# Streamed weights of a hybrid encoder trunk stored in device memory in the order of their 1 MiB transfers

## The chip, the cores and the metric

The kernel runs on one core of a Trainium2 chip. The metric is the device time of one execution in microseconds (us), as the median of several runs; lower is better. All data is float32 in device memory (HBM). The core's on-chip memory has 128 partitions. The core has five engines with instruction streams of their own: TensorE (PE in the profile; PEld is its weight load), VectorE (DVE), ScalarE (ACT), GpSimd (POOL) and SyncE (SP), which here does nothing but issue DMA transfers.

## The reference

Two layers over 256 tokens of width 1024. Each layer has a mixer (an S5 state-space group and a sliding-window attention group side by side) and a channel mixer: a dense SwiGLU in layer 0, a top-2-of-8 expert SwiGLU in layer 1. The norms are modulated by a projection of `c` (six vectors of 1024 a layer, weight `w_ada`).

```python
for l in range(2):
    sh_m, sc_m, g_m, sh_f, sc_f, g_f = split(silu(c) @ w_ada[l] + b_ada[l], 6)
    h = rms_norm(x) * (1 + sc_m) + sh_m
    u, q, k, v = split(h @ w_in[l])                  # 1024 -> 512 + 512 + 128 + 128
    y = concat(rms_norm(s5(u)), rms_norm(attention(q, k, v))) @ w_out[l]
    x = x + g_m * y                                  # s5 ends in a gate by y @ w_glu
    h = rms_norm(x) * (1 + sc_f) + sh_f
    if l == 0: f = (silu(h @ w_gate) * (h @ w_up)) @ w_down          # 1024 -> 2816 -> 1024
    else:      f = sum over each token's 2 experts of 8 of
                   gate * ((silu(h @ w_gate[e]) * (h @ w_up[e])) @ w_down[e])  # 1024 -> 3584 -> 1024
    x = x + g_f * f
out = rms_norm(x)
```

The weights make up nearly all bytes: 48 MiB of `w_ada`, 20 MiB of other mixer weights, 33 MiB of the dense SwiGLU, and 336 MiB of the experts, 42 MiB for each.

## The kernel before

All large weights go through one ring in on-chip memory, `ring`, with `SLOTS` = 7 slots of 8 KiB in each of 128 partitions, so 1 MiB a slot. SP issues the 437 transfers of 1 MiB in one fixed order: 101 from a list `stream` (`w_ada`, `w_in`, `w_glu`, `w_out`, the dense `w_gate`, `w_up`, `w_down`; `load`, L368), and then 42 for each expert (`load_job`, L389), called a job: 28 of gate and up (each 512 rows of a weight by 512 columns) and 14 of down (256 rows by 1024). Before it issues the transfer into a slot, SP waits on a semaphore that says that the slot's last content has been read: for an expert, `e_low`, which DVE counts up.

A slot's semaphore `loaded` tells the readers that the transfer has landed. In the dense and the expert SwiGLU the matrices are split into two parts, for an exact product in three cheaper ones: ACT casts 1024 columns of a slot to `w_hi` (L699, L730, L776), DVE subtracts that from the slot to give `w_lo` (L1057, L1087, L1196), and PE multiplies `w_hi` and `w_lo` with the activations (L1450 to L1454, L1474 to L1476 in the dense part; L1558 to L1560 for gate and up and L1573 to L1575 for down of an expert). A slot makes two such units of twelve 512-column products in all. There are four buffers of `w_hi` and `w_lo` each; `e_free` tells ACT that PE is through with one. The mixers read the slots directly.

Most tokens' rows for an expert are fetched by an indexed DMA from POOL (`gate_f<-x_rows`, L555) while the job before runs, and an expert's output `y_sb` is written by POOL to `products` (L561). In the eighth job (experts are numbered from 0, so that is expert 7) POOL gathers each token's rows from `products` with four indexed DMAs (L568) and combines them with ten elementwise instructions (L575 to L579); the last expert's rows are added at the end by PE.

At the start `prms`, `k_st` (from ACT's queue), `smalls` and `x` (from SP's), and `bcs` (from POOL's, L442) are loaded beside the first weights; POOL and DVE build tables and block matrices meanwhile. PE's first work is the modulation (L1253), whose results ACT copies (L632).

Of the kernel before, what the change touches and what calls it, by code (L numbers as in the profile page):

```python
# [19 lines left out]
P = 128  # L20
D = 1024
KC = D // P
# [3 lines left out]
D_SSM, GROUP, STATE = 512, 16, 64  # L26
UT = D_SSM // P
# [10 lines left out]
FG = F_E // 512  # L38
# [9 lines left out]
SLOTS = 7  # L48
# [22 lines left out]
def build(nc, x, small, prm, bc, cst, w_ada, b_ada, w_in, w_glu, w_out, w_gate, w_up, w_down,  # L71
          moe_gate, moe_up, moe_down, final_g, out):
    with ExitStack() as ctx:
# [3 lines left out]
        def place(name, shape, dt=F32, offset=None):  # L77

            size = 4
            for n in shape[1:]:  # L80
                size *= n
            if offset is None:
                offset = at[0]
                at[0] += (size + 63) // 64 * 64
            return nc.alloc_sbuf_tensor_at(name, shape, dt, offset=offset)
# [7 lines left out]
        ring = place("ring", [P, SLOTS, 2048])  # L93
# [127 lines left out]
        def par(l, name):  # L221
# [10 lines left out]
        loaded = [sem(f"slot{i}_loaded") for i in range(SLOTS)]  # L232
# [8 lines left out]
        projected, proj_out = sem("projected"), sem("proj_out")  # L241
# [5 lines left out]
        glu_psum, glu_sig, ssm_sq, attn_sq, ss_psum = (  # L247
            sem(n) for n in ("glu_psum", "glu_sig", "ssm_sq", "attn_sq", "ss_psum"))
# [8 lines left out]
        e_high, e_low, e_free = sem("e_high"), sem("e_low"), sem("e_free")  # L257
# [21 lines left out]

        stream = []  # L280

        def cols(w, k0, kn, c0, cn):
            return w.rearrange("(k p) n -> p k n", p=P)[:, k0:k0 + kn, c0:c0 + cn]

        MODS = [(0, cg) for cg in range(12)] + [(1, cg) for cg in range(12)]

        def stream_mod(l, cg):
            for half in range(2):  # L290
                stream.append((cols(w_ada[l], 4 * half, 4, 512 * cg, 512), (4, 512),
                               (mod_psum, MODS.index((l, cg)) + 1)))
            at_mod[l, cg] = len(stream) - 2

# [4 lines left out]
        def in_chunk(kind, which):  # L299

            c = {"u": 0, "q": 4, "k": 8, "v": 9}[kind] + (0 if kind == "v" else which)
            return c // 2, P * (c % 2)

        FFN_MODS = MODS[10:]
        GG = FT // 2
# [3 lines left out]
        for l in range(DEPTH):  # L309
            if l == 0:  # L310
                for cg in range(4):
                    stream_mod(0, cg)
            for i in range(5):
                at_in[l, i] = len(stream)
                last = max(n for n, (kind, which) in enumerate(UNITS) if in_chunk(kind, which)[0] == i)
                stream.append((cols(w_in[l], 0, KC, 256 * i, 256), (KC, 256), (projected, 12 * l + last + 1)))
                if l == 0:
                    for cg in ((), (4, 5), (6,), (7,), (8, 9))[i]:
                        stream_mod(0, cg)
            at_glu[l] = len(stream)  # L320
            stream.append((cols(w_glu[l], 0, UT, 0, D_SSM), (UT, D_SSM), (glu_psum, 4 * l + 4)))
            for n in range(4):
                at_out[l, n] = len(stream)
                stream.append((cols(w_out[l], 4 * (n // 2), 4, 512 * (n % 2), 512), (4, 512),
                               (out_psum, 5 * l + (1, 3, 5, 5)[n])))
            if l == 0:
                for g in range(GG):
                    at_gu[g] = len(stream)
                    for i, w in enumerate((w_gate, w_up)):
                        stream.append((cols(w[0], 0, KC, 256 * g, 256), (KC, 256), (e_low, 4 * g + 2 * i + 2)))  # L330
                    if g in GU_MODS:
                        stream_mod(*FFN_MODS[GU_MODS.index(g)])
                for n in range(GG):
                    at_down[n] = len(stream)
                    stream.append((cols(w_down[0], 2 * n, 2, 0, D), (2, D), (e_low, 4 * GG + 2 * n + 2)))
                    if n in DOWN_MODS:
                        stream_mod(*FFN_MODS[len(GU_MODS) + DOWN_MODS.index(n)])
        U0 = 6 * GG
        base = len(stream)

        def slot(n, shape):
            return ring[:, n % SLOTS, :].rearrange("p (a b) -> p a b", a=shape[0])
# [16 lines left out]
        @block.sync  # L359
        def _(sp):  # L360
            sp.dma_start(smalls[:], small).then_inc(c_in, 16)

            def load(n):
                src, shape, _ = stream[n]
                if n >= SLOTS:
                    s, v = stream[n - SLOTS][2]
                    sp.wait_ge(s, v)
                sp.dma_start(slot(n, shape), src).then_inc(loaded[n % SLOTS], 16)  # L368

            for n in range(base):  # L370
                load(n)
                if n == 3:
                    sp.dma_start(xs[:], x[0].rearrange("(t p) d -> p t d", p=P)).then_inc(x_in, 16)

            def load_job(job, expert, first=False):

                def expert_cols(w, k0, kn, c0, cn):
                    return w[bass.ds(expert, 1)].rearrange("a (k p) n -> p (a k) n", p=P)[:, k0:k0 + kn, c0:c0 + cn]
                for k in range(PER_JOB):
                    if k < 4 * FG:  # L380
                        w = (moe_gate, moe_up)[k // 2 % 2][0]
                        src, shape = expert_cols(w, 4 * (k % 2), 4, 512 * (k // 4), 512), (4, 512)
                    else:
                        src, shape = expert_cols(moe_down[0], 2 * (k - 4 * FG), 2, 0, D), (2, D)
                    if first and k < SLOTS:
                        sp.wait_ge(*stream[base + k - SLOTS][2])
                    else:
                        sp.wait_ge(e_low, U0 + UPJ * job + 2 * (k - SLOTS + 1))
                    sp.dma_start(slot(base + k, shape), src).then_inc(loaded[(base + k) % SLOTS], 16)  # L389

            load_job(0, 0, first=True)
            with sp.Fori(1, E) as job:
                load_job(job, job)
            sp.wait_ge(routed, 1)
            more = sp.value_load(over[0:1, 0:1], min_val=0, max_val=1)
            with sp.If(more > 0):
                with sp.Fori(E, JOBS) as job:
                    load_job(job, job - E)
            with sp.Else():
                sp.nop()  # L400
            for t in range(TT):
                sp.wait_ge(normed, 2 * 4 + t + 1)
                sp.dma_start(out[0, P * t:P * t + P, :], xn[:, t, :]).then_inc(stored, 16)
            sp.wait_ge(stored, 16 * TT)
# [1253 lines left out]
```

## Time and profile before

| | |
|---|---|
| Median of 3 runs | 1636.08 us (1635.79 to 1639.28) |
| Profiled execution, its own time | 1635.42 us |
| Its span, first to last instruction | 1633.6 us |
| PE busy | 1499.7 us, 92% |
| DVE busy | 1360.8 us, 83% |
| ACT busy | 934.7 us, 57% |
| POOL busy | 318.7 us, 20% |
| Bytes moved, mean rate | 477.25 MB, 292 GB/s |
| Granted TensorE clock, mean | 0.971 |

The profile was taken of one execution. Its time is 1.8 us longer than its span: the launch and end lie around the span. A wait in the profile is an engine's idle time with the instruction that ended it.

### The profile page before, as it was taken

How to read it: one execution, taken by the hardware profiler on the slowest of the kernel's cores; microseconds unless marked ns; L12 is line 12 of the kernel's file. 1: busy time of each engine (PE TensorE's matmuls, PEld its weight loads, DVE VectorE, ACT ScalarE, POOL GpSimd, SP SyncE). 2: the span in 40 equal slices, each digit the busy share in tenths (PEclk: the TensorE clock that was granted, in tenths of full speed). 3: DMA queues.
4: the chain of work that ended last, by engine and by line, in shares of the span. 5: the costliest groups of instructions: out<-in, count | busy, mean ns of one | idle time of the engine just before them, and what ended most of it. 6: DMA issues, size and time to landing. Idle time of an engine off the chain costs nothing.

```text
span 1633.6 us, 21456 instructions
## 1 busy us (share of the span) xinstructions
PE 1499.7 (92%) x7404; PEld 1200.4 (73%) x7404; DVE 1360.8 (83%) x1464; ACT 934.7 (57%) x1058; POOL 318.7 (20%) x225
## 2 busy tenths in 40 slices
PE   3797979999978796999999999999999999999696
PEld 0676568986766556888888888887887887888485
DVE  7998657644459857999999999999999999999997
ACT  2111243333410114887887887887878878878485
POOL 5377069202037501000000000000000000002600
PEclk9998989999989897999999999999999999999999
DMA  9463458796922024999999999999999999999891
GB/s 358 142 224 128 138 189 288 256 314 230 330 82 78 26 78 157 387 395 344 387 401 346 387 397 347 387 396 348 387 390 353 388 390 348 389 387 355 312 374 76
DMA packets 221173, 477.25 MB, mean 292 GB/s; under 512 B 7840, under 2 KB 40768, under 8 KB 221120
## 3 DMA queue, kind: packets, MB, share of 16 engines
q1 hardware_dynamic: 216336, 460.39, 77.8%
q0 software_dynamic: 4496, 15.75, 2.4%
q8 instruction: 31, 0.51, 0.1%
q10 hardware_dynamic: 288, 0.42, 0.1%
q14 instruction: 22, 0.18, 0.0%
HBM read 469.70 MB, written 6.83 MB: 292 GB/s over the span
## 4 chain that ended last, share of the span: by engine, by line
PE 76%; DVE 16%; issue 3%; ACT 2%; POOL 1%; DMA 1%; DVEq 0%; ACTq 0%; POOLq 0%
PE ps L1558 12%; PE ps L1560 12%; PE ps L1559 12%; PE ps L1573 6%; PE ps L1575 5%; PE ps L1574 5%; PE ps L1383 3%; DVE xn L966 2%; PE ps L1450 2%; PE ps L1454 2%; PE ps L1452 2%; DVE w_lo L1196 2%; PE ps L1253 2%; PE ps L1309 2%; PE ps L1586 1%
## 5 line engine op out<-in xcount | busy, mean ns | idle before, releaser
L1196 DVE TENSOR_TENSOR w_lo<-ring,w_hi 128x1024 fp32r<-128x1024 f32 x672 | 825.0, 1250 | 57.1 <-ACT w_hi L776 24.6
L776 ACT CAST w_hi<-ring 128x1024 fp32r<-128x1024 f32 x672 | 706.3, 1054 | 201.2 <-PE ps L1560 126.4
L1558 PE MATMUL ps<-w_hi,hg_hi 128*128 128x512 f32 x896 | 354.0, 395 | 15.0 <-DVE w_lo L1196 12.9
L1560 PE MATMUL ps<-w_lo,hg_hi 128*128 128x512 f32 x896 | 349.4, 390 | 0.0
L1559 PE MATMUL ps<-w_hi,hg_lo 128*128 128x512 f32 x896 | 349.0, 389 | 0.0
L1558 PEld LDWEIGHTS ps<-w_hi,hg_hi 128*128 128x128 f32 x896 | 168.2, 188 | 53.3 <-DVE w_lo L1196 17.6
L1560 PEld LDWEIGHTS ps<-w_lo,hg_hi 128*128 128x128 f32 x896 | 168.1, 188 | 35.8
L1559 PEld LDWEIGHTS ps<-w_hi,hg_lo 128*128 128x128 f32 x896 | 168.4, 188 | 33.6
L1573 PE MATMUL ps<-w_hi,eT_hi 128*128 128x512 f32 x448 | 178.6, 399 | 5.3 <-DVE w_lo L1196 5.2
L1575 PE MATMUL ps<-w_lo,eT_hi 128*128 128x512 f32 x448 | 174.8, 390 | 0.0
L1574 PE MATMUL ps<-w_hi,eT_lo 128*128 128x512 f32 x448 | 174.5, 390 | 0.0
L561 POOL DMA_DIRECT2D products<-y_sb x8 | 4.5, 560 | 819.1 <-ACT y_sb L767 815.6
L1057 DVE TENSOR_TENSOR w_lo<-ring,w_hi 128x1024 fp32r<-128x1024 f32 x44 | 75.6, 1725 | 53.2 <-ACT w_hi L699 53.2
L1450 PE MATMUL ps<-hT_hi,w_hi 128*128 128x256 f32 x352 | 102.2, 290 | 4.8 <-DVE hT_lo L1066 4.4
L1573 PEld LDWEIGHTS ps<-w_hi,eT_hi 128*128 128x128 f32 x448 | 84.1, 188 | 28.3 <-DVE w_lo L1196 12.1
L1452 PE MATMUL ps<-hT_lo,w_hi 128*128 128x256 f32 x352 | 100.6, 286 | 0.0
L1454 PE MATMUL ps<-hT_hi,w_lo 128*128 128x256 f32 x352 | 100.6, 286 | 0.0
L1575 PEld LDWEIGHTS ps<-w_lo,eT_hi 128*128 128x128 f32 x448 | 84.1, 188 | 18.1
L1574 PEld LDWEIGHTS ps<-w_hi,eT_lo 128*128 128x128 f32 x448 | 84.2, 188 | 16.4
L699 ACT CAST w_hi<-ring 128x1024 fp32r<-128x1024 f32 x44 | 45.9, 1047 | 81.0 <-PE ps L1454 81.0
L1309 PE MATMUL ps<-hT,ring 128*128 128x256 f32 x288 | 69.5, 397 | 10.6 <-DVE hT L868 9.5
L1450 PEld LDWEIGHTS ps<-hT_hi,w_hi 128*128 128x128 f32 x352 | 68.6, 195 | 12.3 <-issue 11.7
(280 smaller groups left out, 1928.9 us busy)
## 6 DMA issues: line engine op xcount, KB each, us to landing
ring<-moe_gate_dram SPq DMA_DIRECT2D x112, 1024.0 KB, 9.4
ring<-moe_up_dram SPq DMA_DIRECT2D x112, 1024.0 KB, 9.2
ring<-moe_down_dram SPq DMA_DIRECT2D x112, 1024.0 KB, 6.5
ring<-w_ada_dram SPq DMA_DIRECT2D x48, 1024.0 KB, 8.0
ring<-w_gate_dram SPq DMA_DIRECT2D x11, 1024.0 KB, 8.1
ring<-w_up_dram SPq DMA_DIRECT2D x11, 1024.0 KB, 5.5
ring<-w_down_dram SPq DMA_DIRECT2D x11, 1024.0 KB, 9.7
ring<-w_in_dram SPq DMA_DIRECT2D x10, 1024.0 KB, 10.0
```

The source lines that it names most:

```text
L776: nc.scalar.copy(w_hi[(U0 + u) % SPLITS][:], ring[:, n % SLOTS, UNIT * (u % 2):UNIT * (u % 2) + UNIT]).then_inc(e_high, 1)
L1196: TTo(w_lo[(U0 + u) % SPLITS][:], ring[:, n % SLOTS, UNIT * (u % 2):UNIT * (u % 2) + UNIT], w_hi[(U0 + u) % SPLITS][:].bitcast(F32), ALU.s ...
L1309: ins = M(ps[:, 7, 0:T], w[:, kc, c0:c0 + P], hT[:, kc, :], start=(i == 0), stop=(i == KC - 1))
L1450: M(o, hi[:, kk, part], hT_hi[:, kc, :], start=(kc == 0 and f == 0), stop=False, skip_group_check=True)
L1452: M(o, hi[:, kk, part], hT_lo[:, kc, :], start=False, stop=False, skip_group_check=True)
L1454: ins = M(o, lo[:, kk, part], hT_hi[:, kc, :], start=False, stop=(kc == KC - 1), skip_group_check=True)
L1558: M(bank, hg_hi[:, kk, :], hi[:, part], start=(kk == 0), stop=False)
L1559: M(bank, hg_lo[:, kk, :], hi[:, part], start=False, stop=False)
L1560: ins = M(bank, hg_hi[:, kk, :], lo[:, part], start=False, stop=(kk == KC - 1))
L1573: M(bank, eT_hi[:, f, :], hi[:, part], start=(f == 0), stop=False)
L1574: M(bank, eT_lo[:, f, :], hi[:, part], start=False, stop=False)
L1575: ins = M(bank, eT_hi[:, f, :], lo[:, part], start=False, stop=(f == FE_T - 1))
```

## The change

No instruction of PE, DVE, ACT or POOL changes. The host function `kernel` now stores every streamed weight so that the 1 MiB of each transfer is one contiguous block, laid out as the slot is: for each of the 128 partitions the 8 KiB of its row of the slot, one after another (`blocks`). The transfers are the same in number, size, order, queue and waits, and each puts the same values at the same places of the slot.

Before, a transfer of `w_ada`, `w_out`, `w_glu` and an expert's gate or up read 4 pieces of 2 KiB for each partition, one of `w_in` and the dense gate or up 8 pieces of 1 KiB, and one of a down weight 2 pieces of 4 KiB. The pieces of neighbouring partitions were a row of the weight apart: 14 KiB for an expert's gate and up, 4 KiB (so without a gap) for a down weight. Now each partition's source is one piece of 8 KiB, directly behind that of the partition before.

```diff
-        def cols(w, k0, kn, c0, cn):
-            return w.rearrange("(k p) n -> p k n", p=P)[:, k0:k0 + kn, c0:c0 + cn]
...
-                stream.append((cols(w_ada[l], 4 * half, 4, 512 * cg, 512), (4, 512),
+                stream.append((w_ada[l, 2 * cg + half], (4, 512),
...
-                stream.append((cols(w_in[l], 0, KC, 256 * i, 256), (KC, 256), (projected, 12 * l + last + 1)))
+                stream.append((w_in[l, i], (KC, 256), (projected, 12 * l + last + 1)))
...
-                sp.dma_start(slot(n, shape), src).then_inc(loaded[n % SLOTS], 16)
+                sp.dma_start(ring[:, n % SLOTS, :], src).then_inc(loaded[n % SLOTS], 16)
...
-                def expert_cols(w, k0, kn, c0, cn):
-                    return w[bass.ds(expert, 1)].rearrange("a (k p) n -> p (a k) n", p=P)[:, k0:k0 + kn, c0:c0 + cn]
                 for k in range(PER_JOB):
                     if k < 4 * FG:
-                        w = (moe_gate, moe_up)[k // 2 % 2][0]
-                        src, shape = expert_cols(w, 4 * (k % 2), 4, 512 * (k // 4), 512), (4, 512)
+                        w, n = (moe_gate, moe_up)[k // 2 % 2], 2 * (k // 4) + k % 2
                     else:
-                        src, shape = expert_cols(moe_down[0], 2 * (k - 4 * FG), 2, 0, D), (2, D)
+                        w, n = moe_down, k - 4 * FG
+                    src = w[bass.ds(expert, 1), n].rearrange("a p n -> p (a n)")
...
-                    sp.dma_start(slot(base + k, shape), src).then_inc(loaded[(base + k) % SLOTS], 16)
+                    sp.dma_start(ring[:, (base + k) % SLOTS, :], src).then_inc(loaded[(base + k) % SLOTS], 16)
...
+    def blocks(w, kn, cn, by_cols):
+        w = np.asarray(w)
+        lead = w.shape[:-2]
+        r = len(lead)
+        w = w.reshape(lead + (w.shape[-2] // (kn * P), kn, P, w.shape[-1] // cn, cn))
+        first, second = (r + 3, r) if by_cols else (r, r + 3)
+        w = w.transpose(tuple(range(r)) + (first, second, r + 2, r + 1, r + 4))
+        return w.reshape(lead + (-1, P, kn * cn))
```

On SP's queue, where layer 1's mixer weights end and the first expert's begin, these rows stand in the program before (line, transfer with the shape of its pieces, the semaphore it waits for):

```order
L368 DMA ring<-w_in_dram 128x8x256 [waits e_low]
L368 DMA ring<-w_glu_dram 128x4x512 [waits e_low]
L368 DMA ring<-w_out_dram 128x4x512 [waits e_low]
L368 DMA ring<-w_out_dram 128x4x512 [waits projected] x3
L389 DMA ring<-moe_gate_dram 128x4x512 [waits projected] x2
L389 DMA ring<-moe_up_dram 128x4x512 [waits glu_psum]
```

And these in the changed program:

```order
L365 DMA ring<-w_in_dram 128x2048 [waits e_low]
L365 DMA ring<-w_glu_dram 128x2048 [waits e_low]
L365 DMA ring<-w_out_dram 128x2048 [waits e_low]
L365 DMA ring<-w_out_dram 128x2048 [waits projected] x3
L384 DMA ring<-moe_gate_dram 128x2048 [waits projected] x2
L384 DMA ring<-moe_up_dram 128x2048 [waits glu_psum]
```

Nothing moved: the same transfers stand in the same order behind the same waits, and only the pieces (4 x 512 or 8 x 256 elements, now 2048 in one) differ. On PE, DVE, ACT and POOL the rows of the two programs differ in their line numbers alone.

## Rows read from the trace of the kernel before

**Rows 1.** The page: the chain of work that ended last, its share by engine.

```profile
PE 76%; DVE 16%; issue 3%; ACT 2%; POOL 1%; DMA 1%; DVEq 0%; ACTq 0%; POOLq 0%
```

**Rows 2.** Windows by stage: busy us of each engine, granted clock, DMA share, GB/s.

```profile
0.00:60.00 60.00, 25.95 (x112) 11.74 (x112) 50.59 (x95) 11.28 (x20) 31.42 (x30) 1.00 0.90 323
60.00:200.00 140.00, 126.42 (x656) 91.94 (x657) 114.79 (x139) 22.25 (x41) 71.66 (x49) 0.96 0.45 150
200.00:460.00 260.00, 243.87 (x1657) 200.76 (x1655) 138.34 (x133) 96.73 (x118) 91.97 (x65) 0.96 0.76 261
460.00:640.00 180.00, 142.15 (x646) 110.69 (x647) 131.04 (x213) 30.74 (x56) 66.57 (x50) 0.84 0.20 68
640.00:1464.63 824.63, 818.61 (x3717) 673.48 (x3716) 773.04 (x745) 662.00 (x703) 19.86 (x18) 1.00 1.01 375
```

**Rows 3.** Windows of the seventh and the eighth expert's job, columns as above.

```profile
1344.82:1464.63 119.81, 119.14 (x541) 98.01 (x540) 112.34 (x109) 96.28 (x102) 2.45 (x2) 1.00 1.01 376
1464.63:1600.39 135.76, 122.14 (x541) 97.34 (x540) 129.44 (x109) 96.31 (x103) 37.19 (x16) 1.00 0.94 342
```

**Rows 4.** Waits over the whole span: who, for whom, us, times, longest.

```profile
SPq L389 <- DVE w_lo L1196: 788.5, 328, 26.4
...
PE ps L1253 <- DMA ring<-w_ada_dram: 19.0, 8, 7.6
...
ACT w_hi L776 <- DMA ring<-moe_up_dram: 0.4, 1, 0.4
ACT w_hi L730 <- DMA ring<-w_down_dram: 0.3, 1, 0.3
```

**Rows 5.** DMA issues: KB each, median us from issue to landing.

```profile
ring<-moe_gate_dram SPq DMA_DIRECT2D x112, 1024.0 KB, 9.4
...
ring<-moe_down_dram SPq DMA_DIRECT2D x112, 1024.0 KB, 6.5
```

**Rows 6.** Windows inside the sixth job: gate and up transfers, then down.

```profile
1270.00:1300.00 30.00, 30.00 (x140) 24.83 (x139) 28.48 (x27) 24.44 (x27) 0.00 (x0) 1.00 1.05 387
1312.00:1336.00 24.00, 24.00 (x112) 19.83 (x111) 22.25 (x22) 19.06 (x21) 0.00 (x0) 1.00 1.01 400
```

**Rows 7.** Timeline of PE's first work and of ACT around it.

```profile
32.58 1.94 PE L1253 MATMUL ps<-ring,c_pad 128*32 128x512 f32 x8 [0.77 <-DMA ring<-w_ada_dram]
...
4.51 0.23 ACT L640 ACTIVATE sv_step<-prms 128x32 f32<-128x32 f32 x1
...
38.34 0.20 ACT L613 ACTIVATE rstd<-rstd 128x1 f32<-128x1 f32 x1 [14.18 <-DVE rstd L822]
```

**Rows 8.** First DMA issues of POOL and ACT: KB, us to landing.

```profile
bcs<-bc_dram POOLq DMA_DIRECT2D x1, 512.0 KB, 7.7
...
prms<-prm_dram ACTq DMA_DIRECT2D x1, 132.0 KB, 2.4
```

**Rows 9.** Timeline of POOL at the start and in the eighth job.

```profile
3.44 0.73 POOL L442 DMA_DIRECT2D bcs<-bc_dram  x1 [1.74 <-DMA prms<-prm_dram]
...
15.06 0.65 POOL L458 TENSOR_TENSOR st_t<-bcs,sv_cr 128x256 f32<-128x256 f32 x1 [9.24 <-DVE sv_t L912]
...
1506.36 1.89 POOL L575 TENSOR_TENSOR acc<-acc,g 128x1024 f32<-128x1024 f32 x1 [8.40 <-DMA xn<-products,row_u]
...
1533.45 3.25 POOL L579 TENSOR_TENSOR xs<-xs,acc 128x1024 f32<-128x1024 f32 x1
```

**Rows 10.** The chain's piece at the eighth job, and windows around it.

```profile
1489.99 15.82 DMA ring<-moe_up_dram
...
1488.00:1506.00 18.00, 18.00 (x83) 14.91 (x82) 16.76 (x15) 14.33 (x16) 4.87 (x4) 1.00 1.04 393
1506.00:1537.00 31.00, 18.95 (x76) 12.86 (x74) 30.89 (x14) 14.65 (x16) 29.87 (x10) 1.00 0.89 320
```

**Rows 11.** Timeline of ACT and DVE in the eighth job.

```profile
1505.91 1.05 ACT L776 CAST w_hi<-ring 128x1024 fp32r<-128x1024 f32 x1 [0.39 <-DMA ring<-moe_up_dram]
...
1512.69 18.44 DVE L1196 TENSOR_TENSOR w_lo<-ring,w_hi 128x1024 fp32r<-128x1024 f32 x6
```

More of the change, by code:

```diff
@@ L320, in build @@
             at_glu[l] = len(stream)
-            stream.append((cols(w_glu[l], 0, UT, 0, D_SSM), (UT, D_SSM), (glu_psum, 4 * l + 4)))
+            stream.append((w_glu[l], (UT, D_SSM), (glu_psum, 4 * l + 4)))
             for n in range(4):
                 at_out[l, n] = len(stream)
-                stream.append((cols(w_out[l], 4 * (n // 2), 4, 512 * (n % 2), 512), (4, 512),
+                stream.append((w_out[l, n], (4, 512),
                                (out_psum, 5 * l + (1, 3, 5, 5)[n])))
@@ L329, in build @@
                     for i, w in enumerate((w_gate, w_up)):
-                        stream.append((cols(w[0], 0, KC, 256 * g, 256), (KC, 256), (e_low, 4 * g + 2 * i + 2)))
+                        stream.append((w[g], (KC, 256), (e_low, 4 * g + 2 * i + 2)))
                     if g in GU_MODS:
@@ L334, in build @@
                     at_down[n] = len(stream)
-                    stream.append((cols(w_down[0], 2 * n, 2, 0, D), (2, D), (e_low, 4 * GG + 2 * n + 2)))
+                    stream.append((w_down[n], (2, D), (e_low, 4 * GG + 2 * n + 2)))
                     if n in DOWN_MODS:
@@ L363, in load @@
             def load(n):
-                src, shape, _ = stream[n]
+                src = stream[n][0]
                 if n >= SLOTS:
@@ L1644 @@
     ], axis=1).astype(np.float32)
+    def blocks(w, kn, cn, by_cols):
[6 more added lines that the diff above has]
+        return w.reshape(lead + (-1, P, kn * cn))
     nc = bacc.Bacc("TRN2", target_bir_lowering=False, num_devices=1)
     arrays, args = {}, []
-    for name, a in (("x", x), ("small", small), ("prm", prm), ("bc", bc), ("cst", cst), ("w_ada", w_ada),
-                    ("b_ada", b_ada), ("w_in", w_in), ("w_glu", ssm_w_glu), ("w_out", w_out),
-                    ("w_gate", ffn_w_gate), ("w_up", ffn_w_up), ("w_down", ffn_w_down), ("moe_gate", moe_w_gate),
-                    ("moe_up", moe_w_up), ("moe_down", moe_w_down), ("final_g", final_norm_g)):
+    for name, a in (("x", x), ("small", small), ("prm", prm), ("bc", bc), ("cst", cst),
+                    ("w_ada", blocks(w_ada, 4, 512, True)), ("b_ada", b_ada), ("w_in", blocks(w_in, KC, 256, True)),
+                    ("w_glu", blocks(ssm_w_glu, UT, D_SSM, True)[:, 0]), ("w_out", blocks(w_out, 4, 512, False)),
+                    ("w_gate", blocks(ffn_w_gate[0], KC, 256, True)), ("w_up", blocks(ffn_w_up[0], KC, 256, True)),
+                    ("w_down", blocks(ffn_w_down[0], 2, D, True)), ("moe_gate", blocks(moe_w_gate[0], 4, 512, True)),
+                    ("moe_up", blocks(moe_w_up[0], 4, 512, True)), ("moe_down", blocks(moe_w_down[0], 2, D, True)),
+                    ("final_g", final_norm_g)):
         arrays[name + "_dram"] = f(a)
```

## The prediction, written before the result

> **What bounds the kernel now.** I read the chain that ended last first, because it says whether transfers set the end at all. They hardly do: PE has 76% of it, DVE 16%, DMA 1% [rows 1]. 1% of 1633.6 us is some 16 us, and I come back to it, since it is a single piece.
>
> Next come the windows by stage. The reader should compare two columns, PE's busy time with the window and the DMA share. From 640 to 1464.63 us PE is busy 818.61 of 824.63 us at full clock, while the DMA engines are busy too, at a share of 1.01 [rows 2]. So two things look full at once, and the question of this change is which one leads. Before 640 us neither is full: in 60 to 200, 200 to 460 and 460 to 640 us the DMA share is 0.45, 0.76 and 0.20 [rows 2].
>
> The waits decide it. SP waited 788.5 us, 328 times, for DVE to release a slot [rows 4]: the ring is full and the transfers wait for their readers. The readers' waits for a weight are, after the start, 0.4 us once in the experts and 0.3 us once in the dense part [rows 4]. PE's own waits for `w_ada` are 19.0 us in 8 pieces, all at the start [rows 4]. The experts' jobs, then, run at PE's pace: 119.81 us for the seventh, with PE busy 119.14 [rows 3].
>
> **The change part by part.**
>
> *The rate of a transfer.* With pieces of 2 KiB a share of 1.05 gave 387 GB/s, with pieces of 4 KiB a share of 1.01 gave 400 GB/s [rows 6], so 369 and 396 GB/s for a share of one. In time per byte that is 2.71 and 2.53 ps; doubling the piece took off 0.18, so a fixed cost by piece would take off half of that again at 8 KiB: 2.44 ps, or 410 GB/s. That is an estimate from two rows. Its bounds are 396 GB/s (nothing more to gain above 4 KiB) and, on the other side, the 369 GB/s of the gate and up pieces (the new layout is as slow as the slowest of these). I take 410.
>
> *The experts' jobs before the eighth.* A job takes 42 MiB, 44.04 MB, in 119.81 us: 367.6 GB/s is asked for. The supply was already above that. From issue to landing a transfer takes 9.4 us (median; 6.5 for a down weight) [rows 5]. It is issued when its slot is free, seven transfers ahead of its use; a transfer is used up in 119.81/42 = 2.85 us, and some six lie between, so it has about 17 us. Margin: 17 minus 9.4, near 8 us. A higher rate makes the margin larger and nothing else; SP will wait longer for DVE. Term: 0. The cover of this zero is PE, and the price if it were gone is in the rivals.
>
> *The eighth job.* It took 135.76 us, 15.95 more than the seventh [rows 3]. The chain puts 15.82 us of this stretch on one transfer of `moe_up`, issued at 1489.99 [rows 10]. It is tempting to book that as the gain of faster transfers. But in 1488 to 1506 us, while that transfer was under way, PE was busy 18.00 of 18.00 us; the loss comes behind it, in 1506 to 1537 us, where PE was busy 18.95 of 31 us, and there the DMA share is 0.89 and DVE is busy 30.89 us [rows 10]. POOL's ten combining instructions run from 1506.36 to 1533.45 + 3.25 = 1536.70 us [rows 9], and six of DVE's `w_lo` took 18.44 us there, 3.07 us each [rows 11], where PE uses up a unit in 1.43 us. It is POOL and DVE that hold each other up, and both have the same instructions after the change. What a transfer cost is the 0.39 us that ACT waited for the landing before the unit at 1505.91 [rows 11]. Bounds: 0 (PE had work) and 0.4 gained. I take 0.4. POOL's start there depends on four indexed transfers, which may land a few us sooner or later; its ten instructions then meet other units of DVE of the same length, and the stretch moves without shrinking. I book 0, and 1 us either way.
>
> *The dense part and layer 1's mixer.* One wait of 0.3 us for `w_down` [rows 4]; between 0 and 0.3 gained, taken as 0. PE, DVE and POOL lead there in turn [rows 1, 2].
>
> *The start.* PE finished the fourth projection at 32.58 + 1.94 = 34.52 us, after waiting for `w_ada` before each piece [rows 7]. A faster ring ends this sooner, but the results are then copied by ACT, which stands behind its norm until DVE comes to it at 38.34 us [rows 7], and DVE is busy 50.59 of the first 60 us with its tables [rows 2]. So 3.8 us of cover on the late side, and no gain on the early side: 0. If the cover were gone, each us of later `w_ada` would be a us of the whole.
>
> *SP's issuing* is the same 437 transfers, and SP waits far longer than it issues: 0.
>
> **The sum.** 1635.42 (the profiled execution: its span 1633.6 and 1.8 around it) minus 0.4 is 1635.0. The median of the runs is 0.66 above the profiled one, so I predict 1635.7 for the median. Differences within 0.2% (3.3 us) can't be told from none here; I forecast "same", and its own range is 1633 to 1639.
>
> **The rivals.**
>
> *Slower: the new layout feeds the ring below the pace of PE.* The place is every expert's job. The point from which it decides is 367.6 GB/s, and the rows leave no great distance: the gate and up pieces ran at 387. If contiguous 8 KiB pieces ran at 360 GB/s, a job would take 44.04/0.360 = 122.3 us, 2.5 more, and eight jobs 20 us: 1656. For it: supply and demand are within a few per cent, and a regular step of 8 KiB between the partitions could fall on the same parts of the memory. Against it: a down weight is nearly this layout already, two contiguous blocks of 512 KiB with a step of 4 KiB, and ran at 400 GB/s [rows 6] and landed in 6.5 us where gate and up, with their step of 14 KiB, took 9.4 [rows 5]. 6 in 100.
>
> The Trainium skill, "DMA: Bandwidth & Descriptors", section "Latency and other measured facts", reports that loads whose rows lie a large power of two apart (512 KiB and more) fell to between 207 and 103 GB/s. The step of 8 KiB lies far below those. Stretched to every power of two, that rule would slow the new layout, and at its 207 GB/s a job would take 213 us, an estimate. But it would have slowed the down weights too, and the trace's 400 GB/s at a step of 4 KiB says that it did not; I go by the trace.
>
> *Slower: the small loads at the start come late.* `prms`, `k_st` and `bcs` share the DMA engines with the first weights, and their pieces now stand in turn with ones four times as long. `prms` landed after 2.4 us [rows 8] and is needed by ACT at 4.51 [rows 7]; issued at about 0.8, it landed near 3.2, so it has 1.3 us. `bcs` was issued at 3.44 and landed at 11.1 [rows 8, 9]; POOL needs it at 15.06, when DVE's scalars are there [rows 9]: 3.9 us. If both took twice as long, `prms` would be 1.1 us late and `bcs` 3.8 us, and the chain at the start moves by 1.1 to 4.9 us: 1637 to 1641. It decides only from 3.3 us on. Against it: most of `prms` is read before the first weights arrive. 4 in 100 for 1639 or more.
>
> The same page, section "Queues, rings and completion order", says that a DMA engine changes between queues by the packet, so that a queue with longer packets gets more of the engine. No row here shows its effect yet; the 1.1 and 3.8 us above don't rest on it.
>
> *Faster: the landing of the transfers does hold back the eighth job.* If the 15.82 us transfer [rows 10] was on the path, it falls to the 9.4 us of the others, and 6.4 us are gained: 1629. For it: the chain names it, and ACT did come to a slot that had only just been filled. Against it: PE busy 18.00 of 18.00. 5 in 100. Other gains, from fewer pieces disturbing the engines, I give 2 in 100; the same `w_hi` cast takes 1.05 us wherever it stands.
>
> *The change doesn't do what it says*, and the pieces are cut as before: the time is the same, 1635 to 1637, so this falls under "same", with some 5 of its 81 in 100. The remaining 2 in 100 are small losses that no row names.
>
> **How the numbers follow.** Same: 81 in 100. Faster: 5 + 2 = 7. Slower: 6 + 4 + 2 = 12. The range runs from the faster rival, 1629, to 1645, past the late small loads and short of the starved ring; it leaves out the ring at 6 in 100 and a little at each end.
>
> **What the changed profile would show.** The experts' jobs stay at 119.8 us each. The DMA share of a job falls from 1.01 to about 376/410 = 0.92 at the same GB/s; if it stays, the pieces are not longer or not cheaper. Landing times of gate and up fall from 9.4 towards 6 us. SP's wait for `w_lo` grows. The number of packets falls to a half or less. ACT's wait of 0.4 us is gone, and the eighth job still takes 135 us, with `w_lo` at 3 us beside POOL. I am wrong if a job's length moves, if readers wait for slots in the middle of a job, or if the eighth job shrinks by more than 1 us.

## The result

The changed kernel takes 1638.82 us (median of 18 runs, 1637.52 to 1640.03) against 1635.60 us (18 runs, 1632.97 to 1641.02) of the kernel before in the same comparison: ratio 1.0018, 95% interval 1.0011 to 1.0025. So some 3 us were lost; the interval lies wholly above 1, and the 0.2% below which the prediction would not tell a difference from none lies inside it. The profiled execution took 1638.35 us, with a span of 1636.6 us.

The transfers did become what the layout says. The page of the changed kernel, its packets, its main queue (packets, MB, share) and its issues (KB, median us to landing):

```profile
DMA packets 68468, 477.24 MB, mean 292 GB/s; under 512 B 7840, under 2 KB 8000, under 8 KB 12480
...
q1 hardware_dynamic: 63632, 460.39, 72.4%
...
ring<-moe_gate_dram SPq DMA_DIRECT2D x112, 1024.0 KB, 6.0
ring<-moe_up_dram SPq DMA_DIRECT2D x112, 1024.0 KB, 6.3
ring<-moe_down_dram SPq DMA_DIRECT2D x112, 1024.0 KB, 4.8
```

The main queue's line on the page of the kernel before:

```profile
q1 hardware_dynamic: 216336, 460.39, 77.8%
```

Same bytes, less than a third of the packets, and gate and up land after 6.0 to 6.3 us instead of 9.4 [rows 5]. The windows of the changed kernel for the seventh and the eighth job and for 30 us inside the sixth (columns as in [rows 2]):

```profile
1347.89:1467.69 119.80, 119.15 (x541) 98.02 (x540) 112.33 (x109) 96.28 (x102) 2.46 (x2) 1.00 0.97 377
1467.69:1603.36 135.67, 122.21 (x541) 97.27 (x540) 129.63 (x109) 96.32 (x102) 37.29 (x16) 1.00 0.89 341
...
1273.00:1303.00 30.00, 30.00 (x140) 24.83 (x139) 28.49 (x27) 24.45 (x27) 0.00 (x0) 1.00 1.01 398
```

Beside [rows 3] both jobs are as long as they were (119.80 for 119.81, 135.67 for 135.76 us). The experts gave nothing and cost nothing. So the 3 us lie elsewhere, and the chain of work says where. Two steps of it, the third and the fifth modulation group of the dense part (the fourth is not on the chain), of the kernel before and then of the changed one (start, us, what):

```profile
263.87 1.85 PE ps L1253 x16
304.86 1.85 PE ps L1253 x16
```

```profile
263.69 1.85 PE ps L1248 x16
307.57 1.85 PE ps L1248 x16
```

Up to 263 us the two run alike, between these steps 40.99 us become 43.88, and behind them every step is some 3 us later. I call this piece the stretch; each kernel was profiled in one execution, so a stretch is always that of one execution. Its windows, of before and of the change, with a short one inside it:

```profile
263.87:304.86 40.99, 40.57 (x340) 37.35 (x344) 34.14 (x18) 14.47 (x17) 30.64 (x7) 1.00 0.79 261
...
293.00:297.00 4.00, 3.58 (x30) 3.38 (x29) 4.00 (x3) 1.47 (x2) 1.82 (x1) 1.00 0.07 25
```

```profile
263.69:307.57 43.88, 42.04 (x341) 38.76 (x344) 35.22 (x18) 14.47 (x17) 29.26 (x7) 0.96 0.62 240
294.00:297.00 3.00, 2.51 (x12) 2.54 (x13) 3.00 (x5) 0.00 (x0) 0.00 (x0) 0.52 0.32 46
```

The engines have the same instructions, but PE waits longer (43.88 minus 42.04 = 1.84 us idle, before 0.42), and the granted clock, 1.00 throughout before, falls to 0.52 (its 1.2 GHz level) in 294 to 297 us, behind that idling. So of the 2.89 us about half, 1.42, is waiting, and the other 1.47 is PE's busy time, which grew from 40.57 to 42.04 us with the lower clock. The wait is one for `w_lo`; PE's longest in the stretch, before and after:

```profile
295.96 0.39 PE L1450 MATMUL ps<-hT_hi,w_hi 128*128 128x256 f32 x1 [0.42 <-DVE w_lo L1057]
```

```profile
294.49 0.55 PE L1445 MATMUL ps<-hT_hi,w_hi 128*128 128x256 f32 x1 [1.69 <-DVE w_lo L1052]
```

Why was DVE late? It makes `w_lo` for PE here while POOL builds layer 1's tables, of which six instructions have 2048 elements. POOL's timeline (start, us, what, and in brackets the idle time before it), before and after:

```profile
212.31 0.59 POOL L446 DMA_DIRECT2D gate_m<-b_ada_dram  x1 [52.11 <-DVE xs L1042]
218.75 0.53 POOL L446 DMA_DIRECT2D gate_f<-b_ada_dram  x1 [5.85 <-DMA gate_m<-b_ada_dram]
219.27 0.14 POOL L424 MEMSET cos_t<- 128x16 f32 x1
...
270.07 4.59 POOL L418 TENSOR_TENSOR xn<-sin_t,pw_s 128x2048 f32<-128x2048 f32 x1
```

```profile
212.26 0.59 POOL L441 DMA_DIRECT2D gate_m<-b_ada_dram  x1 [52.11 <-DVE xs L1037]
218.18 0.53 POOL L441 DMA_DIRECT2D gate_f<-b_ada_dram  x1 [5.33 <-DMA gate_m<-b_ada_dram]
218.70 0.15 POOL L419 MEMSET cos_t<- 128x16 f32 x1
...
269.48 3.61 POOL L413 TENSOR_TENSOR xn<-sin_t,pw_s 128x2048 f32<-128x2048 f32 x1
```

And DVE's timeline at the same place, before and after:

```profile
269.96 1.23 DVE L1057 TENSOR_TENSOR w_lo<-ring,w_hi 128x1024 fp32r<-128x1024 f32 x1 [2.73 <-ACT w_hi L699]
272.84 8.41 DVE L1057 TENSOR_TENSOR w_lo<-ring,w_hi 128x1024 fp32r<-128x1024 f32 x2 [1.66 <-ACT w_hi L699]
```

```profile
269.79 14.47 DVE L1052 TENSOR_TENSOR w_lo<-ring,w_hi 128x1024 fp32r<-128x1024 f32 x3 [3.15 <-ACT w_hi L694]
```

Before, DVE's `w_lo` began 0.11 us ahead of POOL's wide instruction and took 1.23 us; POOL's then took 4.59 us. After, POOL began 0.31 us ahead of DVE and took 3.61 us, and DVE paid: three `w_lo` took 14.47 us, against 1.23 + 8.41 = 9.64 us with 1.66 us of idle time between them. Counted from the modulation at 263.87 and 263.69 us, the third ended 3.2 us later than before (at 20.57 for 17.38 us), and that is more than PE's supply could take. Part of it comes back towards the end of POOL's tables, as DVE's later rows show, before and after:

```profile
286.33 10.72 DVE L1057 TENSOR_TENSOR w_lo<-ring,w_hi 128x1024 fp32r<-128x1024 f32 x3
```

```profile
289.34 7.28 DVE L1052 TENSOR_TENSOR w_lo<-ring,w_hi 128x1024 fp32r<-128x1024 f32 x3
```

Two of the first three ran beside POOL, and one of the second three. So DVE's busy time over the whole stretch grew by no more than 1.1 us (35.22 for 34.14).

POOL's tables began earlier because its load of a bias, issued at the same time, landed after 5.33 us of waiting, not 5.85. In these two profiles, then, a faster landing goes with a slower kernel; whether it is the cause is for the experiments.

### The profile page after: what moved, and what is told of

Read it like the earlier page. It is cut to its first block, busy times and chain, and to the rows that moved or that the text cites. A ratio compares the mean times of both kernels' runs of the same rounds, so it can differ in the third digit from the quotient of the medians.

```text
span 1636.6 us, 21372 instructions
## 1 busy us (share of the span) xinstructions
PE 1501.4 (92%) x7404; PEld 1201.8 (73%) x7404; DVE 1361.4 (83%) x1464; ACT 934.6 (57%) x1058; POOL 318.3 (19%) x225
## 3 DMA queue, kind: packets, MB, share of 16 engines
q0 software_dynamic: 4496, 15.75, 2.5%
## 4 chain that ended last, share of the span: by engine, by line
PE 77%; DVE 16%; issue 3%; ACT 2%; POOL 1%; DVEq 0%; ACTq 0%; POOLq 0%
PE ps L1553 12%; PE ps L1555 12%; PE ps L1554 12%; PE ps L1568 6%; PE ps L1570 5%; PE ps L1569 5%; PE ps L1378 3%; DVE xn L961 2%; PE ps L1445 2%; PE ps L1449 2%; PE ps L1447 2%; PE ps L1248 2%; DVE w_lo L1191 2%; PE ps L1304 2%; PE ps L1581 1%
## 5 line engine op out<-in xcount | busy, mean ns | idle before, releaser
L1570 PEld LDWEIGHTS ps<-w_lo,eT_hi 128*128 128x128 f32 x448 | 84.1, 188 | 18.1
```

The costliest lines, as they stand in the source:

```text
L1570: ins = M(bank, eT_hi[:, f, :], lo[:, part], start=False, stop=(f == FE_T - 1))
```

## The experiments

Theory P (phase): the loss is the place of POOL's tables against DVE's `w_lo`, which the landing of the bias load sets; the layout does nothing else. Rival D: the layout itself costs time in the dense part (DVE, ACT or PE disturbed by the longer packets). Rival E: it comes from the experts' weights. Later a third, rival S: `w_ada` at the start moves PE's work. Every median stands beside that of the kernel before in the same comparison. That kernel itself jumps between two lengths, 1633 to 1637 and 1638 to 1641 us: below 1637 us lay 25, 18, 20 and 29 of its 35 runs in the four comparisons, and none of the changed kernel's 18. So a median over 12 runs can jump by 3 us where few of them change sides, and I count runs below 1637 beside it.

### The new layout for a part of the weights

`experts_only`: `moe_gate`, `moe_up` and `moe_down` new, the others old.

> Only the experts' 336 transfers are contiguous; all that runs before 640 us is as in the kernel before. Theory (POOL's start of layer 1's tables, at 218.97 instead of 219.54 us, makes VectorE pay for one more long POOL instruction at 265 to 300 us): POOL starts at 219.5 us as before, the stretch is as before, and the time is the kernel before's, within 0.1% (1635 to 1636.5). Rival (the experts' streams, or a lower granted clock with the denser transfers, cost the 3 us): all or most of the 3 us is here, 1638 to 1639.

1635.88 us against 1635.87, ratio 1.0001 (0.9988 to 1.0014), 7 of 12 runs below 1637; the bias wait was 6.01 us, the stretch 41.59, so 0.6 us longer than in the kernel before, and not the same as expected. `all_but_experts`: the reverse.

> Everything but the experts' weights is contiguous. Theory: POOL's bias load lands in 5.3 instead of 5.9 us, its tables start near 219.0 us, and the whole 3 us are here: 1638 to 1639. Rival (experts or clock): near 1635.6.

1639.30 us, ratio 1.0009 (0.9997 to 1.0021), 1 of 12 below 1637; bias wait 5.30, stretch 43.82. The experts' weights, 336 of 437 transfers, are out of it: rival E falls.

Four more kernels divided the rest. `plus_ada` and `plus_gate_up` add one more new layout to `experts_only`, as here for the second:

```
-    stream.append((cols(w[0], 0, KC, 256 * g, 256), (KC, 256), (e_low, ...)))
+    stream.append((w[g], (KC, 256), (e_low, ...), 1))
...
-    ("w_gate", ffn_w_gate), ("w_up", ffn_w_up),
+    ("w_gate", blocks(ffn_w_gate[0], KC, 256, True)), ("w_up", blocks(...)),
```

> Experts' weights and w_ada in the new layout, all others in the old. Theory (the loss comes from how soon POOL's bias load lands at 212 to 218 us, beside transfers of w_gate, w_up and w_ada): of the transfers under way there more bytes are of w_gate and w_up than of w_ada, so the wait stays near 5.9 us, the stretch from the fifth modulation group near 41.0 us, median near 1636. Rival (w_ada arrives earlier at the start, PE's work moves there, and with it the windows in which its clock is granted): median 1638 to 1639, with the loss wherever the clock is lower.

> Experts' weights, w_gate and w_up in the new layout, all others in the old. Theory: wait for the bias 5.3 to 5.5 us, POOL's tables start 16.1 us ahead of the first dense modulation, stretch 43.8 us, median near 1639. Rival (w_ada at the start): median near 1636, few of its runs above 1638.

`but_ada` and `but_gate_up` take the same one back from the changed kernel.

> All weights in the new layout but w_ada. Theory: wait for the bias 5.3 to 5.5 us, stretch 43.8 us, median near 1639. Rival (w_ada at the start): median near 1636.

> All weights in the new layout but w_gate and w_up. Theory: wait for the bias near 5.9 us, stretch near 41.0 us, median near 1636. Rival (w_ada at the start): median 1638 to 1639.

The kernel before ran at 1635.65 us beside these four. The table has all seven; each ratio is to the kernel before in its own comparison.

| new layout of `w_gate`, `w_up` | kernel | median us | ratio (95%) | below 1637 | bias wait us |
|---|---|---|---|---|---|
| no | `experts_only` | 1635.88 | 1.0001 (0.9988 to 1.0014) | 7 of 12 | 6.01 |
| no | `plus_ada` | 1637.69 | 1.0010 (0.9997 to 1.0023) | 6 of 12 | 5.85 |
| no | `but_gate_up` | 1635.49 | 1.0006 (0.9994 to 1.0018) | 7 of 12 | 5.76 |
| yes | `plus_gate_up` | 1638.32 | 1.0011 (1.0000 to 1.0022) | 3 of 12 | 5.44 |
| yes | `but_ada` | 1638.61 | 1.0015 (1.0004 to 1.0027) | 2 of 11 | 5.41 |
| yes | `all_but_experts` | 1639.30 | 1.0009 (0.9997 to 1.0021) | 1 of 12 | 5.30 |
| yes | the changed kernel | 1638.82 | 1.0018 (1.0011 to 1.0025) | 0 of 18 | 5.33 |

The column of counts divides at `w_gate` and `w_up`: 20 of 36 runs below 1637 without their new layout, 6 of 53 with it. The wait for the bias divides at the same place. Two transfers are under way when the load of the bias is issued at 212.31 us: one of `w_up`, issued at 209.01, and one of `w_ada`, issued at 209.42. The layout of `w_ada` does not divide the waits or the counts; rival S falls as the main cause, though `plus_ada`'s median missed the 1636 expected by 1.7 us. The expected 43.8 us of the stretch was not met in the profiles of `plus_gate_up` and `but_ada` (40.98 and 40.99): these happened to be executions of 1631.6 and 1633.9 us in span, on the short side, where 3 of 12 and 2 of 11 runs lay. The timeline of POOL, then of DVE, of `plus_gate_up`:

```profile
268.69 4.60 POOL L416 TENSOR_TENSOR xn<-sin_t,pw_s 128x2048 f32<-128x2048 f32 x1
...
268.58 1.23 DVE L1055 TENSOR_TENSOR w_lo<-ring,w_hi 128x1024 fp32r<-128x1024 f32 x1 [2.73 <-ACT w_hi L697]
```

DVE is first by 0.11 us, as in the kernel before. This is not the distance to the edge: the two starts are 0.10 or 0.11 us apart in all seven executions with a stretch of 40.98 or 40.99 us, though POOL's tables began at times that differ by 0.6 us against PE. The engines fall into one of a few fixed orders. In `but_gate_up`, with a stretch of 41.61 us, the order is another, and the two stand 0.72 us apart (DVE's shown first):

```profile
268.55 1.83 DVE L1055 TENSOR_TENSOR w_lo<-ring,w_hi 128x1024 fp32r<-128x1024 f32 x1 [2.12 <-ACT w_hi L697]
...
269.27 4.59 POOL L416 TENSOR_TENSOR xn<-sin_t,pw_s 128x2048 f32<-128x2048 f32 x1
```

### The bias wait taken off the path

POOL's wait for the bias, with the load behind it, goes behind the tables, in the old layout (`before_free`) and in the new (`after_free`):

```
-    pool.wait_ge(gbias_in, 48)
-    load_gate(gate_f1, b_ada[1, G_F * D:(G_F + 1) * D], gbias_in)
     pool.wait_ge(turned, 8)
     first_columns(...).then_inc(table1, 1)
+    pool.wait_ge(gbias_in, 48)
+    load_gate(gate_f1, b_ada[1, G_F * D:(G_F + 1) * D], gbias_in)
```

> The kernel before with POOL's wait for the bias load and the next bias load moved behind the tables, so that no transfer decides when the tables start. Theory: the start moves to 217 us or so and is then the same in both layouts; the time may be anything within some 5 us of 1636, since the phase is another, but it is the same as that of the changed kernel with the same edit, within 1 us. Rival: this one stays some 3 us faster than its partner.

> The changed kernel with the same edit. Theory: within 1 us of its partner with the old layout, and the stretch from the third to the sixth dense modulation the same length in both. Rival: 3 us slower than its partner.

1639.40 us (ratio 1.0016, 1.0006 to 1.0027) and 1639.28 us (1.0017, 1.0008 to 1.0025), beside 1635.87 of before. With the landing out of the matter the layouts differ by 0.1 us. And the old layout got as slow as the changed kernel by an edit of POOL's order alone, which starts its tables earlier (216.35 us). The two stretches, 43.16 and 41.28 us, differ, so equal medians don't rest on equal profiles here. PE was idle for 1.21 us of the first, and its clock was lower behind that (0.96 over the stretch); it was idle for 0.82 us of the second, at 1.00 throughout.

### The phase set by hand

A small memset of POOL in front of the tables shifts them. `after_delay` is the changed kernel with one:

```
+    link(nc.gpsimd.memset(tab_t[1][:, 0:4, :], 0.0))
     first_columns(...).then_inc(table1, 1)
```

> The changed kernel with one instruction of POOL ahead of layer 1's tables, which sets 512 elements a partition of scratch to zero and takes about 0.6 us, so that the tables start as late as in the kernel before (near 219.5 us). Theory: most runs get back the kernel before's length from 263 to 305 us, and the median falls from 1638.8 to about 1636. Rival (the 3 us are from something else in the denser transfers): 1638 to 1639.

1638.94 us against 1636.86, ratio 1.0005 (0.9991 to 1.0019), 3 of 12 below 1637. The stretch came back to 40.99 us as expected, the median did not, and the profiled execution itself took 1639.95 us: a miss for theory P. So I made four more on the kernels of the last part, `before_free` and `after_free`, with two such memsets of 8 columns each (`old_early`, `new_early`) or with a third one of 3 columns behind them (`old_late`, `new_late`).

> The old layout, with the start of layer 1's tables taken off the bias load and set by two short scratch instructions of POOL to where it was in the changed kernel, some 6.7 us after ScalarE's norm. Theory (the start alone decides): the stretch from the third to the fourth dense modulation after it is 43 to 44 us, and most or all runs are at 1638 or more, median 1638.5 to 1639.5, although not one transfer has the new layout. Rival (the layout): 1635 to 1636.

> The same with a third scratch instruction of 0.5 us, so that the tables start 7.2 us after the norm, where they did in the kernel before. Theory: like the kernel before: the stretch 41 us in most runs, median 1634.5 to 1636.5, some runs near 1640. Rival: no different from old_early.

> The new layout with the early start. Theory: as old_early within 0.7 us, 1638 to 1640. Rival (the layout costs by itself): 3 us above old_early.

> The new layout with the late start. Theory: as old_late within 1 us. But the run with a delay behind the bias load came out at 1638.9 with the stretch at 41 us, because PE's clock was at its lower level for longer at other places; if the new layout brings those by itself, this one is 1 to 3 us above old_late, and that much of the 3 us isn't the start of the tables. Rival (the layout): equal to new_early.

| kernel | median us | ratio to 1636.61 (95%) | below 1637 | stretch us |
|---|---|---|---|---|
| `old_early` | 1639.27 | 1.0012 (1.0000 to 1.0024) | 1 of 12 | 43.87 |
| `old_late` | 1636.84 | 0.9999 (0.9985 to 1.0012) | 6 of 12 | 40.99 |
| `new_early` | 1638.16 | 1.0004 (0.9991 to 1.0016) | 3 of 12 | 40.99 |
| `new_late` | 1638.67 | 1.0007 (0.9994 to 1.0019) | 3 of 12 | 40.99 |

`old_early` is the strongest single row for P. It has the old layout throughout, its tables began at 219.44 us, and its windows show the changed kernel's stretch, lower clock and all:

```profile
264.40:308.27 43.87, 42.02 (x340) 38.74 (x344) 35.23 (x18) 14.46 (x17) 29.78 (x8) 0.96 0.78 255
```

`new_late` has the new layout and the short stretch:

```profile
262.51:303.50 40.99, 40.57 (x340) 37.35 (x344) 34.15 (x18) 14.46 (x17) 31.17 (x8) 1.00 0.68 270
```

In `new_early` I missed the aim: its tables came 0.4 us later against PE than those of `old_early`, and its stretch was the short one. Put together, taking the start of the tables against PE's first dense modulation (235.02 us in before, so 219.27 is 15.75 us ahead of it):

| tables ahead of PE by, us | stretch us | kernels' profiled executions |
|---|---|---|
| 15.1 to 15.4 | 41.6 (40.99 in `after_delay`) | `experts_only`, `plus_ada`, `but_gate_up`, `after_delay` |
| 15.5 to 15.8 | 41.0 | before, `old_late`, `new_early`, `new_late`, `plus_gate_up`, `but_ada` |
| 16.1 | 43.8 to 43.9 | the changed kernel, `all_but_experts`, `old_early` |
| 18.0 to 18.1 | 43.2, 41.3 | `before_free`, `after_free` |

Between the second and the third row 0.3 us of phase make 2.8 us of stretch, and each of these two rows holds old and new layouts of the dense weights: there the phase decides the stretch, not the layout. The first and the last row divide by layout, by 0.6 and by 1.9 us (in the first the new one is also the last to start, at 15.1 us), and in both it is the new one that has the shorter stretch. So rival D, as far as it has the layout cost time in the stretch, falls.

That the phase of the tables is all that the layout does is not shown by this, and the counts speak against it. `after_delay`, `new_early` and `new_late` together have 9 of 36 runs below 1637, although their profiled executions all have the short stretch; `old_late` and the kernel before in the same two comparisons have 44 of 82.

### The wide instructions cut

If the loss is the waiting of DVE for a whole instruction of POOL, shorter ones leave less to lose. `after_split` and `before_split` cut POOL's six instructions of 2048 elements into two of 1024 each.

```
+    for q in (slice(0, PAIRS // 2), slice(PAIRS // 2, PAIRS)):
+        ...
+        ops.tensor_tensor(new, a, cl, ALU.mult)
+        link(ops.tensor_tensor(tt, b, sl, ALU.mult))
+        ins = ops.tensor_tensor(new, new, tt, join)
```

> The changed kernel with the six table instructions of 2048 elements a partition each cut into two of 1024. Theory: VectorE waits for POOL's instruction under way, so its w_lo take about 2.8 instead of 4.2 to 4.8 us there, about TensorE's pace of 2.88; the stretch that took 43.9 us falls to 29 to 31, and the time by 10 to 14 us, to about 1625 to 1629. Rival (the sum of POOL's time counts, not how it is cut): 1638 to 1639.

> The same edit in the kernel before. Theory: the same time as its partner with the new layout, within 0.5 us, since no unit is now held up for longer than TensorE's pace and the start of the tables no longer matters. Rival (the layout itself costs): 3 us faster than the partner.

1635.34 us (ratio 0.9991, 0.9979 to 1.0002) and 1634.78 us (0.9985, 0.9974 to 0.9995), against 1636.86, and all 12 runs of each below 1637. The stretch is 40.32 us in both layouts. The long length is gone, and with it all of the difference but 0.56 us. The windows of the stretch, of `after_split` and then of `before_split`:

```profile
263.30:303.62 40.32, 40.32 (x340) 37.30 (x344) 33.50 (x18) 14.47 (x17) 33.91 (x13) 1.00 0.67 261
```

```profile
262.83:303.15 40.32, 40.32 (x340) 37.30 (x344) 23.37 (x18) 14.46 (x17) 34.43 (x13) 1.00 0.80 265
```

PE is busy 40.32 of 40.32 us in both. So nothing that DVE and POOL do to each other reaches PE any more, and that holds in `after_split` although its tables began 16.2 us ahead of PE, past the phase that cost 2.9 us without the cut. It is also why the gain that I had expected (10 us and more) was missed: I had left out PE's own work, which fills the stretch. The pace of `w_lo` was not the limit. It depends on the order here too; first DVE in `after_split`, then in `before_split`:

```profile
269.39 9.13 DVE L1075 TENSOR_TENSOR w_lo<-ring,w_hi 128x1024 fp32r<-128x1024 f32 x3 [3.13 <-ACT w_hi L717]
```

```profile
268.93 1.36 DVE L1080 TENSOR_TENSOR w_lo<-ring,w_hi 128x1024 fp32r<-128x1024 f32 x1 [2.74 <-ACT w_hi L722]
271.81 1.82 DVE L1080 TENSOR_TENSOR w_lo<-ring,w_hi 128x1024 fp32r<-128x1024 f32 x1 [1.51 <-ACT w_hi L722]
274.69 1.78 DVE L1080 TENSOR_TENSOR w_lo<-ring,w_hi 128x1024 fp32r<-128x1024 f32 x1 [1.06 <-ACT w_hi L722]
```

Three `w_lo` beside POOL's instructions of 1024 took 9.13 us (3.04 each) in the one and 4.96 us in the other.

`after_split_both` cuts POOL's ten combining instructions of the eighth job as well, from 1024 elements to 512.

> The changed kernel with the tables split, and with POOL's ten combining instructions in the eighth job cut in two as well, 1024 to 512 elements. Theory: there VectorE has no slack (busy 112 of 119.8 us), so it is POOL's summed time that counts: the eighth job stays at 135 us, within 1.5. Rival (the cut counts there too): the job falls to 122 to 125 us and the time by another 10.

1632.63 us (1631.23 to 1633.64), ratio 0.9970 (0.9960 to 0.9979): 4.2 us below the kernel before in the same comparison. The changed kernel was measured in another one; its median there is 6.2 us higher. The eighth job fell from 135.67 us in the changed kernel to 132.82, between what theory (within 1.5 us of 135) and rival (122 to 125) had named:

```profile
1464.24:1597.06 132.82, 124.55 (x541) 96.75 (x540) 127.32 (x109) 96.38 (x103) 49.16 (x26) 1.00 0.91 349
```

## Why the prediction was right and where it was wrong

*The bound.* Right. PE leads in the experts' jobs, and faster transfers end in longer waits for slots, 815.8 us for 788.5 [rows 4]. The waits of the changed kernel over the whole span:

```profile
SPq L384 <- DVE w_lo L1191: 815.8, 329, 26.5
...
PE ps L1248 <- DMA ring<-w_ada_dram: 17.3, 8, 7.5
...
POOL acc L570 <- DMA xn<-products,row_u: 15.4, 1, 15.4
...
POOL gate_f L441 <- DMA gate_m<-b_ada_dram: 5.3, 1, 5.3
```

*The rate.* Too high. The window above gives 398 GB/s at a share of 1.01, 394 for a share of one, where I took 410; at 4 KiB it was 396 [rows 6]. So nothing more is gained above 4 KiB, which was my lower bound, and a job's share is 0.97, not 0.92. No time hung on it.

*The seven jobs.* Right, 119.80 us. The rival of a starved ring falls: 8 KiB pieces with a step of 8 KiB ran at 398 GB/s. The Trainium skill's rule on rows a large power of two apart ("DMA: Bandwidth & Descriptors", "Latency and other measured facts") is from copies with steps of 512 KiB and more; at the step of 8 KiB the trace shows none of it.

*The eighth job.* The landing was indeed not on the path: ACT's wait of 0.4 us is gone from the waits, and the job took 135.67 us, 0.09 less instead of 0.4. POOL's combining began later, after 15.41 us of waiting, not 8.40 [rows 9], because its indexed transfers now landed in 12.0 and 14.1 us (median) for 8.6 and 9.1:

```profile
acc<-products,row_u POOLq DMA_INDIRECT x2, 12.0
xn<-products,row_u POOLq DMA_INDIRECT x2, 14.1
```

The Trainium skill says ("DMA: Bandwidth & Descriptors", "Queues, rings and completion order") that a DMA engine takes its queues in turn and changes between them only at the end of a packet. The later landings of these rows agree with it; the earlier one of the bias load in the dense part (5.33 for 5.85 us) does not follow from it, and no run here isolates the cause of either. The stretch moved without shrinking, as forecast.

*The start.* Right. PE ended its fourth projection sooner than before (it began the last one at 30.80 us, not at 32.58 [rows 7]), and DVE kept all of it: PE's next work, the first projection of the mixer, began at 60.56 us in both. The rival of the small loads that come late falls: `prms` landed after 2.3 us for 2.4, `bcs` after 8.8 us for 7.7 and not after twice as long, and POOL's first use of it began at 15.05 us for 15.06.

*The dense part.* Here the prediction failed. The step was "between 0 and 0.3 gained, taken as 0. PE, DVE and POOL lead there in turn", and it should have been a loss of 2.9 us. I priced what the change does to waits for weights, and the waits for weights were indeed nothing. I did not ask what a landing sets in motion. POOL's wait of 5.85 us for `gate_m`'s bias stands in the same view of waits; behind it in POOL's order stand tables of wide instructions, and beside them DVE's `w_lo`. For the eighth job I worked this question out and allowed 1 us. In the dense part I skipped it. There a start of POOL's tables 0.4 us sooner against PE put POOL ahead of DVE, three `w_lo` ended 3.2 us later, and PE lost 2.9 us: 1.4 by waiting, and 1.5 by its clock, which stood at its lower level for some 3 us behind the idle time. `old_early` made the same stretch (43.87 us) and much the same median (1639.27 for 1638.82 us) out of the old layout with the start alone. The sum missed by 3.1 us, and it forecast no change where there is one clear of the noise; that the time lies inside "same"'s own range of 1633 to 1639 is luck.

*What stays open.* Whether the new layout costs anything beyond the phase. The split pair says 0.56 us, the free pair -0.1, the early pair -1.1, the late pair +1.8; with two lengths 3 to 5 us apart and 12 runs each, the last two can't be told from none. But the counts of the new layout with a delay (9 of 36 runs below 1637 for 44 of 82) suggest that something more goes with the layout as long as POOL's instructions are wide. It is not in the stretch: the profiled executions of `after_delay`, `new_late` and `after_free` have short ones and took 1638.5 to 1640.0 us. All three have TensorE's granted clock lower than in the kernel before in 370 to 384 us, and once more for some 3 us behind 644 us. Here `new_late` and then `old_late`, with the same 11.01 us of PE busy:

```profile
370.00:384.00 14.00, 11.01 (x46) 8.88 (x44) 5.20 (x5) 3.63 (x5) 5.97 (x7) 0.76 0.33 112
```

```profile
370.00:384.00 14.00, 11.01 (x63) 9.70 (x62) 6.43 (x6) 4.08 (x6) 5.44 (x7) 0.88 0.34 112
```

And the second place, of the same two:

```profile
643.00:649.00 6.00, 4.66 (x13) 3.73 (x14) 5.64 (x8) 3.03 (x6) 2.32 (x3) 0.72 0.41 153
```

```profile
643.00:649.00 6.00, 4.95 (x21) 3.85 (x22) 5.70 (x7) 4.04 (x7) 2.03 (x3) 1.00 0.48 162
```

`new_early` and `plus_gate_up`, with the same layout of `w_gate` and `w_up`, do not show it; their profiled executions took 1633.1 and 1633.4 us. Which of it is the layout and which is chance stays open. So does what the kernel before does in its own long executions, as none of them was profiled.

## What to carry to other kernels

A transfer that no matrix product waits for can still set the start of work on an engine in program order; for every wait on a landing, small ones too, ask what the engine does next and which other engine shares something with it there. Where two engines hold each other up by whole instructions, ask which of them starts first: here 0.3 us decided between a stretch of 41.0 and one of 43.8 us. A kernel can then have two lengths, and a median over few runs tells little; count the runs on each side. Cutting the long instructions left only the short side here (all 12 runs, in both layouts), and that was worth more than the faster transfers, which gained nothing.

## What the runs showed of the hardware

- The kernel before has two lengths, 3 to 5 us apart, and in 18 to 29 of 35 runs the shorter; with six instructions of POOL cut in two all 12 runs were of the shorter. No long execution of it was profiled.
- DVE's `w_lo` of 1024 elements took 1.23 us alone and up to 5.6 us beside POOL's of 2048 (4.56 us in one shown row). Beside POOL's of 1024, three took 9.13 us in one kernel and 4.96 us in another: which engine is first counts, besides the length.
- With pieces of 8 KiB on the ring's queue the effect on other queues went both ways. The 512 KiB load of the bias landed sooner (a wait of 5.33 for 5.85 us), that of `bcs` at the start later (8.8 for 7.7 us), and indexed transfers later (12.0 for 8.6 and 14.1 for 9.1 us).
- PE idle for 1.69 us at a stretch was followed by 3 us at the 1.2 GHz level (granted clock 0.52); that cost as much as the waiting.
- Pieces of 8 KiB moved 394 GB/s for a share of one, those of 4 KiB 396, those of 2 KiB 369.
